# A hybrid decoder trunk: softmax reciprocal ahead of its broadcast, queries by pairs, ScalarE cast, weight buffers 3 and 3

### What is the reference?

```python
for l in range(DEPTH):                                # 4; T = 2064, D = 1024
    z = rmsnorm(h, attn_norm_g[l])
    q, k, v, f_logit, xr, yr = split(z @ w_in[l])     # q, k, v, xr, yr: 512 wide; 8 heads of 64
    c = cumsum(log_sigmoid(f_logit + b_f[l]))         # forget gates
    s = q @ k.T / 8 + c[query] - c[key]               # causal
    attn = softmax(s) @ v
    xc = causal_conv4(xr)
    r, i = sigmoid(xc @ w_ga), sigmoid(xc @ w_gx)     # block diagonal
    a = exp(8 * r * log_sigmoid(L))
    hr = scan(a, sqrt(1 - a * a) * i * xc)            # h_t = a_t h_(t-1) + u_t
    rec = hr * gelu(yr)
    h = h + concat(rmsnorm(attn), rmsnorm(rec)) @ w_out[l]
    h = h + square(relu(rmsnorm(h, mlp_norm_g[l]) @ w_up[l])) @ w_down[l]   # 4096 wide
out = rmsnorm(h, final_g)[16:]
```

### Which lines change?

The 65th row's logarithm gets its exponential of -x on the one row, in LS (a new entry `oe`, one step after `of`), and the DMA then broadcasts the reciprocal; the full-tile exponential at `ox` goes. The cast of the convolution's output to CB moves from GpSimd to ScalarE. From the second tile of a half on, the queries of pair p are projected, and their extra rows copied, right after that pair's last score of the tile before; they were done for all four pairs between the tiles. The first tile's extra rows are copied before the last value products. WM has 3 buffers and WR 3 (they were 4 and 2), and the very last MLP unit uses WR. Some weights of the merging move.

```diff
-NWM = 4
-NWR = 2
+NWM = 3
+NWR = 3
...
-        return ... + [(0.0, ("cb", r, t)), (n * 0.0067, ("yr", r, t)), (1.0, ("gl", r, t))]
+        return ... + [(1.5, ("cb", r, t)), (n * 0.0067, ("yr", r, t)), (2.5, ("gl", r, t))]
...
+            out.append((2.0, ("gap", r)))
             out.append((TN[j] * 0.0034 + 2.0, ("nss", r, j)))
...
+        if n == len(js):
+            out.append((0.0, ("qms", r)))
+            out += [(0.0, ("qaug", r, js[0], p)) for p in range(4)]
         out.append((1.7, ("v", r, i)))
-    out.append((0.0, ("qms", r)))
     late = []
+    out += [(TN[js[0]] * 0.0034, ("q", r, js[0], p)) for p in range(4)]
     for a, j in enumerate(js):
-        out.append((0.0, ("qaug", r, j)))
-        for m in range(4):
-            out.append((TN[j] * 0.0034, ("q", r, j, m)))
...
-            if late and late[0][0] <= t:
+            while late and late[0][0] <= t:
                 out.append(late.pop(0)[1])
             if t < len(sl):
                 p, i = sl[t]
                 out.append((slot_cols(j, i)[1] * 0.00085 + 0.2, ("s", r, j, p, i)))
+                if i == last_key(j) and j != js[-1]:
+                    out.append((0.0, ("qaug", r, j + 1, p)))
+                    out.append((TN[j + 1] * 0.0034, ("q", r, j + 1, p)))
...
                     out.append((3.0, ("of", r, j, p)))
+                    late.append((t + 1, (1.0, ("oe", r, j, p))))
                     late.append((t + 6, (0.8, ("ox", r, j, p))))
+                    late.sort(key=lambda a: a[0])
...
 def ring_of(u):
+    if u[0] == "dn" and u[1:] == (2 * DEPTH - 1, 3, 3):
+        return "wr"
...
+            elif kind == "cb":                       # ScalarE; was pool.tensor_copy
...
+                act.activation(out=CB[:, :, 0:N], in_=C[r % 2][t % 2][:, :, 0:N], func=AF.Copy).then_inc(*up("rc_cb", r, t))
...
-            elif kind == "ox":
+            elif kind == "oe":
                 _, r, j, p = e
                 k = ON[e[1:]]
-                act_q.wait_ge(*at("bc%d" % (k % 2), *e[1:]))
-                act.activation(out=rc[:, 0:TN[j]], in_=rc[:, 0:TN[j]], func=AF.Exp, scale=-1.0).then_inc(*up("o_rc", *e[1:]))
+                act_q.wait_ge(*at("o_ln", *e[1:]))
+                for b in range(2):
+                    row = 64 * (k % 2) + 32 * b
+                    a = act.activation(out=LS[row:row + 1, 0:TN[j]], in_=LS[row:row + 1, 0:TN[j]], func=AF.Exp, scale=-1.0)
+                a.then_inc(*up("o_rc", *e[1:]))
...
-                pool_q.wait_ge(*at("o_rc", *e[1:]))
+                pool_q.wait_ge(*at("bc%d" % (k % 2), *e[1:]))
                 pool_q.wait_ge(*at("o_cp", *e[1:]))
                 pool.tensor_tensor(out=a, in0=a, in1=RC[r % 2][k % 2][:, 0:TN[j]], op=ALU.mult).then_inc(*up("a_mul", *e[1:]))
...
             elif kind == "qaug":
-                _, r, j = e
+                _, r, j, p = e
...
                 if j != HALF[r % 2][0]:
-                    sp_q.wait_ge(*at("s_mm", SN[(r, j - 1, 3, last_key(j - 1))]))
-                sp.dma_start(out=QO[64:67, :, 0, 0:TN[j]], in_=KO[67:70, :, 0, cols]).then_inc(*dma("qaug", r, j))
-                sp.dma_start(out=QO[0:3, :, 1, 0:TN[j]], in_=KO[3:6, :, 1, cols]).then_inc(*dma("qaug", r, j))
-            elif kind == "of":
+                    sp_q.wait_ge(*at("s_mm", SN[(r, j - 1, p, last_key(j - 1))]))
+                sp.dma_start(out=QT[64:67, 2 * p, 0:TN[j]], in_=KT[67:70, 2 * p, cols]).then_inc(*dma("qaug%d" % p, r, j))
+                sp.dma_start(out=QT[0:3, 2 * p + 1, 0:TN[j]], in_=KT[3:6, 2 * p + 1, cols]).then_inc(*dma("qaug%d" % p, r, j))
+            elif kind == "oe":
...
-                sp_q.wait_ge(*at("o_ln", *e[1:]))
+                sp_q.wait_ge(*at("o_rc", *e[1:]))
```

More of the change, by code:

```diff
@@ L148, in front @@
         n = TN[steps[t][1]]
-        return [(n * 0.0067, ("xr", r, t))] + [(vec(n, 2), ("cv", r, t, k)) for k in range(4)] + [(0.0, ("cb", r, t)), (n * 0.0067, ("yr", r, t)), (1.0, ("gl", r, t))]
+        return [(n * 0.0067, ("xr", r, t))] + [(vec(n, 2), ("cv", r, t, k)) for k in range(4)] + [(1.5, ("cb", r, t)), (n * 0.0067, ("yr", r, t)), (2.5, ("gl", r, t))]
     def back(t):
@@ L229, in mix_entries @@
     out.append((0.0, ("reload", r, js[0])))
-    out.append((14.0, ("gap", r)))
     for k, (_, e) in enumerate(late):
         out.append(e)
+        if e[1][0] == "oe":
+            out.append((14.0, ("gap", r)))
         if e[1][0] == "ox" and late[k + 1][1][1][0] == "as":
@@ L321, in unit_of @@
     if k in ("up", "dn"):
-        return "wm", [(k, e[1], e[2], e[3] // 2)]
+        u = (k, e[1], e[2], e[3] // 2)
+        return ring_of(u), [u]
     if k in ("xr", "yr"):
@@ L470, in build_once @@
     ON = {s: n for n, s in enumerate(OFS)}
+    UPS = {e[1:]: n for n, e in enumerate(e for e in ORDER if e[0] == "up")}
+    ups = list(UPS)
     VN = {e[1:]: n for n, e in enumerate(e for e in ORDER if e[0] == "v")}
-    UPS = {e[1:]: n for n, e in enumerate(e for e in ORDER if e[0] == "up")}
     NORMS = {}
@@ L664, in pe_scores @@
             pe_q.wait_ge(*at("q_dve", r, j, p))
-            pe_q.wait_ge(*at("qaug", r, j))
+            pe_q.wait_ge(*at("qaug%d" % p, r, j))
             pe_q.wait_ge(*at("k_act", r, HALF[r % 2][-1], 3))
@@ L783, in act_program @@
                 act.activation(out=X[x][:, :, 3:3 + TN[j]], in_=S2[0][:, :, 0:TN[j]], func=AF.Copy).then_inc(*up("rc_x", r, t))
+            elif kind == "cb":
+                _, r, t = e
+                N = TN[steps_of(r)[t][1]]
+                for c in range(2):
+                    act_q.wait_ge(*at("rc_c0", r, t, c))
+                if t > 0:
+                    act_q.wait_ge(*at("g1_mm", r, t - 1))
+                act.activation(out=CB[:, :, 0:N], in_=C[r % 2][t % 2][:, :, 0:N], func=AF.Copy).then_inc(*up("rc_cb", r, t))
             elif kind == "gl":
@@ L878, in act_program @@
                 N = TN[j]
-                rc = RC[r % 2][k % 2]
                 act_q.wait_ge(*at("pv", SN[(r, j, p, last_key(j))]))
@@ L904, in o_at @@
         return js[(k // 2) % len(js)], 2 * (k // 2 // len(js)) + k % 2
-    ups = list(UPS)
     def dve_scale(e, dst, src, ks, last, gcol):
@@ L1169, in pool_program @@
             kind = e[0]
[L1170 to L1179, removed]
+            if kind == "gx" and e[1] % 2 == 1 and e[2] == len(steps_of(1)) - 1 and e[1] // 2 + 1 < nl:
                 pool_gates(e[1] // 2 + 1)
@@ L1214, in sp_program @@
         KO = KT.rearrange("p (a b) n -> p a b n", b=2)
-        QO = QT.rearrange("p (a b) n -> p a b n", b=2)
         for e in ORDER:
```

### Where does the old version spend its time?

The page is one execution under the profiler, slowest core; times in us unless marked ns, Lnnn a source line. Parts: engine busy times, 40 slices in busy tenths (PEclk is TensorE's granted clock), DMA queues, the critical chain, the costliest instruction groups (busy, mean ns, idle before and its releaser), DMA issues.

```text
span 4050.7 us, 53609 instructions; the slowest of 8 cores (4017.9 to 4050.7 us)
## 1 busy us (share of the span) xinstructions
PE 3482.7 (86%) x18920; PEld 1856.0 (46%) x18920; DVE 1905.8 (47%) x3414; ACT 1816.3 (45%) x3077; POOL 456.3 (11%) x621
## 2 busy tenths in 40 slices
PE   5658888999889888899989888789998988779998
PEld 1223444455545434455545444344555544334565
DVE  7524632256535652236634663224754465222445
ACT  4443545534443445544544354553445345455222
POOL 0111111101110011100011011110111101111000
PEclk8878999999989999999999999999999999999999
DMA  5254354453566334444466434435347633544344
GB/s 134 46 36 92 66 57 49 63 127 68 79 63 149 56 66 53 49 89 103 71 84 99 95 63 63 49 47 127 77 73 77 110 91 55 72 42 80 63 94 110
DMA packets 91302, 312.42 MB, mean 77 GB/s; under 512 B 11752, under 2 KB 31144, under 8 KB 85416
## 3 DMA queue, kind: packets, MB, share of 16 engines
q0 software_dynamic: 58176, 206.66, 30.1%
q1 hardware_dynamic: 32872, 102.33, 16.6%
HBM read 455.68 MB, written 33.75 MB: 121 GB/s over the span
## 4 chain that ended last, share of the span: by engine, by line
PE 53%; DMA 14%; DVE 13%; ACT 11%; issue 5%; SPq 2%; POOL 1%; ACTq 0%; DVEq 0%; POOLq 0%
PE f L543 24%; PE o L543 15%; DMA HB<-CB 6%; DMA HA<-CB 4%; PE s L656 4%; DMA QT<-KT 3%; DVE ZT L105 3%; ACT HB L96 3%; PE o L691 3%; PE s L675 2%; ACT QT L96 2%; DVE HB L105 2%; PE s L676 2%; ACT RL L96 1%; ACT HA L96 1%
## 5 line engine op out<-in xcount | busy, mean ns | idle before, releaser
L99 DVE TENSOR_TENSOR U<-RL 128x384 bf16<-128x384 f32 (+2 forms) x640 | 392.0, 617 | 791.1 <-ACT RL L96 789.4
L543 PE MATMUL f<-U,WM 128*128 128x512 bf16 (+2 forms) x3296 | 663.9, 349 | 10.3 <-DVE HB L99 10.0
L543 PE MATMUL f<-ZT,WM 128*128 128x384 bf16 (+2 forms) x3288 | 652.5, 346 | 6.2 <-DVE HA L99 5.7
L96 ACT ACTIVATE HB<-s 128x768 bf16<-128x768 f32 (+4 forms) x720 | 472.8, 690 | 261.8 <-PE s L676 199.7
L543 PEld LDWEIGHTS f<-U,WM 128*128 128x128 bf16 x3296 | 325.1, 100 | 282.9 <-issue 43.1
L675 PE MATMUL s<-QT,KT 70*128 70x384 bf16 (+5 forms) x864 | 276.6, 320 | 195.9 <-DMA QT<-KT 84.3
L543 PEld LDWEIGHTS f<-ZT,WM 128*128 128x128 bf16 x3288 | 321.5, 99 | 264.9 <-issue 32.3
L543 PE MATMUL o<-ZT,WM 128*128 128x384 bf16 (+2 forms) x1928 | 374.5, 347 | 38.5 <-DVE HA L108 14.1
L543 PE MATMUL f<-ZT,WR 128*128 128x384 bf16 (+2 forms) x1608 | 323.1, 351 | 53.0 <-DMA WR<-w_mix 42.9
L99 DVE TENSOR_TENSOR HA<-f,HA 128x512 f32<-128x512 f32 x216 | 149.0, 690 | 421.2 <-PE f L543 412.7
L543 PE MATMUL o<-U,WM 128*128 128x384 bf16 (+2 forms) x1824 | 338.8, 333 | 7.3 <-DVE HB L99 5.9
(11 more groups left out here) (142 smaller groups left out, 3880.6 us busy)
## 6 DMA issues: line engine op xcount, KB each, us to landing
WM<-w_mlp POOLq DMA_DIRECT2D x256, 512.0 KB, 5.7
WR<-w_mix POOLq DMA_DIRECT2D x132, 512.0 KB, 6.2
hd<-HA SPq DMA_DIRECT2D x6, 2048.0 KB, 9.7
HA<-hd SPq DMA_DIRECT2D x6, 2048.0 KB, 13.3
hd<-HB SPq DMA_DIRECT2D x6, 1536.0 KB, 8.4
HB<-hd SPq DMA_DIRECT2D x6, 1536.0 KB, 9.5
HA<-hin SPq DMA_DIRECT2D x4, 2048.0 KB, 14.2
HA<-CB SPq DMA_DIRECT2D x64, 128.0 KB, 10.3
```

Source lines behind the costliest of these rows:

```text
L96: return self.carry(self.engine.activation(**operands))
L99: return self.carry(self.engine.tensor_tensor(**operands))
L543: a = pe.matmul(fill_bank(e)[:, 0:TN[j]], lhsT=w[:, kc, (m % 2) * 128:(m % 2) * 128 + 128], rhs=moving[:, kc, :], start=(kc == 0), stop=(k ...
```

### What were the times without the change?

| | before |
|---|---|
| time, median of 3 runs | 4040.7 us |
| profiled execution, its own time | 4051.71 us |
| its span (slowest core) | 4050.7 us |
| TensorE matmul (PE) busy | 3482.7 us, 86%, 18920 instructions |
| VectorE (DVE) busy | 1905.8 us, 47% |
| ScalarE (ACT) busy | 1816.3 us, 45% |
| GpSimd (POOL) busy | 456.3 us, 11% |
| mean granted clock of TensorE, this core | 0.943 |
| packets on the DMA queues | 312.42 MB, mean 77 GB/s |

### Faster or slower?

Run time went down by 2.9%.

The changed kernel takes 3919.84 us (median of 4 runs, 3919.34 to 3922.81). Its ratio to the kernel before is 0.9705, with a 95% interval of 0.9682 to 0.9728: 2.95% faster, some 120 us. The forecast was 3925 us.

A forecast was written before the change was run, and what follows sets the result against it. The prediction took TensorE to bound the kernel, with 568 us idle at most to regain. Its terms summed as 4040 - 84 - 30 - 20 - 25 + 20 + 25 = 3926 us; it predicted 3925, range 3865 to 4005.

The forecast's parts named there:

- TensorE bounds the kernel: Whole kernel: TensorE is busy 3482.7 of 4050.7 us, no matmul is removed, so 568 us idle is the most recoverable.
- The first score of a tile waits 84 us for the copy of the queries' rows: First score product of later tiles: 84.3 us in 12 waits; copies issued three pairs ahead take off all 84 us.
- ScalarE's stand behind the broadcast: Attention: ScalarE's 85.0 and 69.0 us hold before its full-tile exponential goes; 25 of the scores' 106 us credited.
- Moving the cast to ScalarE: Gate product: waits 54.9 us for GpSimd's cast; ScalarE is faster but may queue behind other work, so 20 us saved.
- The third mixing buffer: Mixing weights' loads: they hold TensorE 42.9 us in 7 waits; a third buffer should save about 30 us.
- the MLP's lost one: MLP weights: a charge of 25 us for giving up the fourth buffer.
- The strongest rival: MLP weights: GpSimd held at its 80 multiplies costs TensorE 3 us each, time about 4120 us; chance of slower 0.06.
- The added work of ScalarE: ScalarE: one-row exponentials and casts, less full-tile exponentials, add about 65 us net, of which 20 us are charged to TensorE.

### Why was the prediction right in its total and wrong in its terms?

The kernel is 120 us faster (ratio 0.9705), where 115 were forecast. **The main cause is that ScalarE no longer stands waiting for the broadcast DMA in the middle of the attention.** With the reciprocal's exponential alone put back behind the DMA, the changed kernel took 4013 us instead of 3920, with ScalarE idle for 223 us in front of it; the kernel before with that move alone took 3968.5 instead of 4040. The total came out by luck, because errors of opposite sign met. Step by step:

- *TensorE bounds the kernel, and its idle time of 568 us is the most that can be had.* TensorE did bound it, and idle time fell from 568 to 484 us. But the time also fell by 46 us of busy time with the same 18920 matmuls, which the prediction counted as fixed. In the last attention stage the granted clock went from 0.93 to 0.98 as idle time fell from 47.8 to 24.6 us, and 10.7 us less busy time came with it. A wait removed there was worth more than its row.
- *The first score of a tile waits 84 us for the copy of the queries' rows; taking them pair by pair removes it, and all 84 us are gained.* The row and the removal were right, the gain was not, and this is the step that failed worst. The wait was removed twice over: in the changed kernel with the reciprocal put back it is absent, through the pairs; in the kernel before with the reciprocal moved alone it is 0.7 us, since that move puts the broadcast of the last pair behind the copy in SyncE's queue, where it stood ahead. So the pairs were worth little beside the other part: with the queries put back by tile the kernel took 3936 us, 16 more and not 84, and the 16 are not clear of the noise. And in every kernel without the copy's wait another one is long, that of the attention's sum of squares (a TensorE product over the output that GpSimd has multiplied) for GpSimd: 22 us before, and 75 us with the reciprocal put back, 103 with its move alone and 99 in the changed kernel. The multiply there waits for the last pair's broadcast, whose median from issue to landing is 5.9 to 10.5 us by tile size; the prediction had no term for this.
- *ScalarE's stand behind the broadcast is worth 25 of the scores' 106 us of waiting for it.* Too small by three to four times: 93 us when the move is taken away from the changed kernel. Added alone it gave 72, but there it also removed the copy's wait. The scores' wait for ScalarE is 59 us after the change and 129 with the move taken away; TensorE's busy time rose with it by 21 us, which no row of waits holds. The page "PSUM — Partial Sum Buffer" of the Trainium skill ("Engine vs sequencer instructions") says that "ScalarE/VectorE/GpSimdE queues are strict FIFO". The trace of the kernel with the reciprocal put back agrees: ScalarE has 5.04 us of idle time before the reciprocal, and does the scores' exponential only then.
- *Moving the cast to ScalarE saves 20 us.* Wrong in sign: it costs 49. With the cast back on GpSimd the kernel took 3871 us. The wait that the prediction priced, of the first gate product for the cast, did fall by 21 us (54.9 to 33.9), but that of the second gate product for ScalarE rose by 24 (21 to 45). ScalarE was expected to need about 0.8 and 0.7 us for a cast and took 1.06 and 0.84, and what stands behind the cast in either queue was not priced. In ScalarE's queue that is the gates' tanh and the MLP's relu. In GpSimd's it is the weight loads, and these came no later: the wait for mixing weights is 15.8 us with the cast on either engine. The waits for the convolution alone, put on ScalarE, cost some 15 us; the rest is about the casts' own 36 us.
- *The third mixing buffer saves 30 us and the MLP's lost one costs 25.* The first was near, the second a charge for nothing: with the rings put back the kernel took 3959 us, 39 more, and with three MLP buffers TensorE waited 0.6 us for MLP weights. The strongest rival, that GpSimd's queue held at its multiply would bring those weights late, did not occur, though GpSimd stood 688 us at that multiply.
- *The added work of ScalarE costs TensorE 20 us.* ScalarE's busy time rose by 78 us, where about 65 were expected. The casts among it cost what the step on them says. For the row's exponentials no cost shows in the last attention stage, which became 34 us shorter while ScalarE's busy time in it rose from 142 to 148 us; no run takes them alone.

The differences when one part is put back into the changed kernel, 93 + 16 - 49 + 39, make 99 of the 120 us. From the other side more stays open: from the kernel with the reciprocal moved alone (3968.5) to the changed one are 49 us, of which the other three parts, at the same prices, make 6. The remaining 43 us belong to the altered weights of the merging, the earlier copy for the first tile, or to how the parts act together. No run takes these apart, so the prices are those of a part removed last, and not shares of the 120.

### What carries over to other kernels?

A DMA's latency in the middle of an engine's queue can cost what stands behind it dearly: here ScalarE's 223 us behind a broadcast cost the kernel 93, where 25 were forecast. Do the small computation ahead of the DMA and let an engine whose followers can wait stand for the landing. When a trace names a DMA that lands late, look at the issuing queue for what stood ahead of it before crediting a change of the copy itself, and ask which wait becomes the next one: 84 us of waiting for the copy went, and 77 us more of waiting for GpSimd came. And do not compare engines by an instruction's duration alone: on GpSimd the 40 casts took 56 us and on ScalarE 36, and the kernel was 49 us faster with them on GpSimd.

### What was not expected of the hardware?

- An exponential of one row takes as long as one of 128: 522 ns for 1x384 against 0.52 us for 128x384. The two rows of a pair are thus dearer than the full tile they replace, 160 operations for 80. The page "ScalarE: Activation LUTs" of the Trainium skill ("Rules for kernel authors") budgets about 0.3 us, for an ACTIVATE whose bias is a pointer operand, and 0.83 ns per element, an estimate of 0.62 us for 384 by its figures; the measurement is lower and decides.
- GpSimd's casts have a wide spread: the median of the 24 of the second half of the sequence was 828 ns before and 1826 ns in the changed kernel with the cast back on GpSimd (3871 us), the longest 2640 and 2638. The median overstates it, as these are two shapes and a mix of short and long ones: the 128x768 casts had a mean of 1317 ns before and 1605 there. The page "SBUF — State Buffer" of the Trainium skill ("SBUF: two separate sides") says that GpSimd and some VectorE operations take a shared port pair in turn, each holding it for a whole instruction. The spread would fit that, but no run here shows which operation stood in the way, or that one did.
- The last attention stage took fewer us of busy time when it held less idle time: 212.8 us at a granted clock of 0.93 with 47.8 us idle, 202.1 us at 0.98 with 24.6 us idle, for 1147 and 1137 matmuls.
